# The real DFT's symmetry in both Fourier mixers of a hybrid diffusion step

**Trace summary.** One profiled execution on the slowest core, in us unless ns is written; L12 is line 12 of the kernel. 1 busy time (PEld: TensorE's weight loads), 2 busy tenths in 40 slices (PEclk: granted clock), 3 DMA queues, 4 the chain that ended last, 5 costly groups with the idle time before them and its releaser, 6 DMA issues.

```text
span 3126.8 us, 46036 instructions
## 1 busy us (share of the span) xinstructions
PE 2755.8 (88%) x17344; PEld 2663.9 (85%) x17344; DVE 1636.7 (52%) x2448; ACT 919.5 (29%) x1247; POOL 946.0 (30%) x420
## 2 busy tenths in 40 slices
PE   3887999997399999978898987999999697999997
PEld 3676999996299999977887886999999487999997
DVE  7667636465875574654433335736655525323235
ACT  3112323233232232332322223323223322323232
POOL 2014333333543333332110113333333213333332
PEclk9998999998699999989988888999999898999999
DMA  7332424343033343321110111424433101222221
GB/s 254 101 121 95 145 92 144 127 138 105 27 115 121 114 149 113 132 71 65 41 41 28 36 46 40 154 101 135 146 116 121 62 21 50 72 74 74 74 74 68
DMA packets 83942, 297.48 MB, mean 95 GB/s; under 512 B 10048, under 2 KB 11520, under 8 KB 83456
## 3 DMA queue, kind: packets, MB, share of 16 engines
q1 hardware_dynamic: 78336, 285.25, 27.2%
q10 hardware_dynamic: 5504, 10.79, 1.0%
HBM read 293.07 MB, written 2.93 MB: 95 GB/s over the span
## 4 chain that ended last, share of the span: by engine, by line
PE 78%; DVE 13%; ACT 3%; issue 3%; DMA 1%; POOL 1%; ACTq 0%; DVEq 0%; SPq 0%; POOLq 0%
PE acc L443 75%; DVE rows L1185 2%; DVE rows L1163 2%; PE sacc L443 2%; DVE rows L1154 1%; DMA raw<-in_stream 1%; DVE products L1261 1%; DVE rows L1248 1%; DVE pt_lo L1206 1%; PE sacc L462 1%; PE acc L700 1%; POOL w_lo L344 0%; DVE scratch L1405 0%; DVE x L1239 0%; POOL h_lo L354 0%
## 5 line engine op out<-in xcount | busy, mean ns | idle before, releaser
L344 POOL TENSOR_TENSOR w_lo<-raw,w_hi 128x1024 fp32r<-128x1024 f32 (+2 forms) x336 | 815.7, 2428 | 2021.1 <-ACT w_hi L790 2021.1
L443 PE MATMUL acc<-h_hi,w_hi 128*128 128x322 f32 x3408 | 802.9, 317 | 152.4 <-POOL h_lo L354 76.1
L443 PE MATMUL acc<-h_lo,w_hi 128*128 128x322 f32 x3408 | 798.1, 316 | 0.0
L443 PE MATMUL acc<-h_hi,w_lo 128*128 128x322 f32 x3408 | 792.1, 314 | 0.0
L443 PEld LDWEIGHTS acc<-h_hi,w_hi 128*128 128x128 f32 x3408 | 583.6, 192 | 171.4 <-issue 113.3
L790 ACT ACTIVATE w_hi<-raw 128x1024 fp32r<-128x1024 f32 (+2 forms) x336 | 350.2, 1043 | 1060.6 <-PE acc L443 1008.3
L443 PEld LDWEIGHTS acc<-h_lo,w_hi 128*128 128x128 f32 x3408 | 587.9, 193 | 0.0
L443 PEld LDWEIGHTS acc<-h_hi,w_lo 128*128 128x128 f32 x3408 | 587.8, 193 | 0.0
L1261 DVE SCALAR_TENSOR_TENSOR products<-raw,cond 128x1024 f32<-128x1024 f32 x372 | 474.2, 1315 | 18.3 <-ACT cond L1101 8.6
L1239 DVE SCALAR_TENSOR_TENSOR x<-acc,mod,x 128x128 f32 (+1 forms) x360 | 136.4, 434 | 453.3 <-PE acc L443 453.3
L1307 DVE SCALAR_TENSOR_TENSOR conv<-acc,conv_w,conv 128x644 f32<-128x644 f32 x176 | 156.6, 890 | 399.3 <-ACT conv L893 292.7
(11 more groups left out here) (155 smaller groups left out, 2540.7 us busy)
## 6 DMA issues: line engine op xcount, KB each, us to landing
raw<-in_stream SPq DMA_DIRECT2D x544, 512.0 KB, 3.3
x<-in_x ACTq DMA_DIRECT2D x8, 322.0 KB, 10.2
out_y<-y ACTq DMA_DIRECT2D x8, 322.0 KB, 3.0
cond<-in_cond ACTq DMA_DIRECT2D x2, 1024.0 KB, 6.3
inv_count<-in_inv_count ACTq DMA_DIRECT2D x1, 1328.0 KB, 6.3
rows<-in_rope ACTq DMA_DIRECT2D x1, 644.0 KB, 4.7
conv_w<-in_conv_w ACTq DMA_DIRECT2D x4, 88.0 KB, 2.0
cache<-in_cache ACTq DMA_DIRECT2D x1, 320.0 KB, 2.9
```

The costliest lines, as they stand in the source:

```text
L344: nc.gpsimd.tensor_tensor(lo, raw[slot][:, 0:raw_size], hi.bitcast(f32), ALU.subtract).then_inc(unit_done[slot], 1)
L443: done = nc.tensor.matmul(o, lhs[lp], r, start=first and z == 0, stop=last and z == 2)
```

**Old kernel.**

- time, median of 3 runs: 3132.05 us (3123.4 to 3132.64)
- the profiled execution: span, first to last instruction (no time of its own is known): 3126.8 us
- PE busy: 2755.8 us, 88% of the span
- DVE / ACT / POOL busy: 1636.7 / 919.5 / 946.0 us
- read from HBM: 293.07 MB, 95 GB/s over the span

**Reference program.**

```python
def fourier_mix(h, w_out):
    B, T, D = h.shape
    hg = h.astype(jnp.float32).reshape(B, T, N_FOURIER_GROUPS, FOURIER_GROUP)
    f = jnp.fft.fftn(hg, axes=(1, 3), norm='ortho').real
    return f.astype(h.dtype).reshape(B, T, D) @ w_out
```

**Patch.** Since the input is real, the cosine part of a DFT is even and the sine part odd, so half the frequencies give all. The channel table has 256 columns for each group (128 cosines, the middle frequency, 127 sines) in place of 512. The token tables have 258 latent and 66 context columns for the even part, 256 and 64 for the odd. All tables fit in three units. The stages become:

- *Stage 1*: ten products (two pairs of groups by five token tiles), each 12 matmuls of 256 columns. The middle frequency of each group is copied apart into `nyquist`.
- *Stage 2*: nine products (`folded`), each 12 matmuls of 256 or 258 columns and three of 64 or 66.
- *Stage 3*: the projection: for each of eight output chunks m, 15 matmuls of 324 columns into an even part and 12 of 320 into an odd part. The weights are folded on the chip: a `near` unit holds two halves of the rows, a `far` unit their mirror, and DVE adds and subtracts them in place (`near_unit`) before ACT rounds and POOL cuts.
- `update_folded` adds the even and the odd part to `x` in eight pieces, four of which run backwards over the token columns.

Four results can be open at a time (`strip`). In layer 0 PE does 24 of the 32 late modulations (12 during the norm, 4 in stages 1 and 2, 8 in stage 3) and DVE 8.

```diff
+    units = [("table", j) for j in range(TABLE_UNITS)]
...
+        units += pe[:12]
+        for j in range(4):
+            units += [dve[2 * j], dve[2 * j + 1], pe[12 + j]]
+    units.append(("nyquist", 0))
+    for m in range(KC):
+        units += [("near", m), ("far", m)] + ([("pe", MODS - LAST_PE + m)] if late else [])
...
+        def strip(i, size=512):
+
+            return acc[i // 2 % 2][:, i % 2, 0:size]
...
+                if late:
+                    pe.wait_ge(ada_biased, 1)
+                    for j in range(12):
+                        modulation(late[j], j)
...
+                for m in range(KC):
+                    wait_unit(near[m])
...
+                    if last:
...
+                        modulation(last[m], m)
...
+                def near_unit(m):
+
+                    act.wait_ge(w_near, n.near + m + 1)
+                    act.wait_ge(unit_done[far[m] % SLOTS], far[m] // SLOTS + 1)
+                    if m >= 2:
+                        act.wait_ge(result_ready, base + m - 1)
+                    split_unit(near[m], w_hi[m % 2][:], UNIT)
...
+                for m in range(KC):
+                    if m + 2 < KC:
+                        near_unit(m + 2)
+                    else:
+                        round_ring(m + 2 - KC, n.unit // SLOTS + 1, base + m + 1)
+                    act.wait_ge(result_taken, base + m + 1)
+                    square(x[:, m, :])
...
+                spans = ((0, 0, CTX, SEQ_COS, SEQ_SIN), (1, LAT0, LAT, 0, 0))
...
+                for z, x0, size, e0, o0 in spans:
+                    half = size // 2
+                    add(x[:, m, x0:x0 + half + 1], even[:, e0:e0 + half + 1], gates[z][0])
+                    done = add(x[:, m, x0 + size - 1:x0 + half:-1], even[:, e0 + 1:e0 + half], gates[z][0])
+                done.then_inc(x_near, 1)
...
+                def near_unit(m):
...
+                    dve.wait_ge(raw_ready[a_], 16 * (near[m] // SLOTS + 1))
+                    dve.wait_ge(raw_ready[b_], 16 * (far[m] // SLOTS + 1))
+                    nc.vector.tensor_tensor(raw[a_][:, 0:4 * P], raw[a_][:, 0:4 * P], raw[b_][:, 0:4 * P], ALU.add
+                                            ).then_inc(w_near, 1)
...
+                for m in range(KC):
+                    update_folded(layer, m, base)
+                    if m + 2 < KC:
+                        near_unit(m + 2)
+                    dve.wait_ge(summed, n.squared + m)
+                    add_square(row(SUM), n.squared + m, summed)
```

More of the change, by code:

```diff
@@ new lines, in fnet @@
+            def fnet(layer):
+                r0, u0 = n.result, n.unit
+                late = [u0 + u for u in fnet_place(layer, "pe", 0, MODS - LAST_PE)]
+                last = [u0 + u for u in fnet_place(layer, "pe", MODS - LAST_PE)]
+                near = [u0 + u for u in fnet_place(layer, "near")]
+                table = [u0 + u for u in fnet_place(layer, "table")]
+                if late:
+                    pe.wait_ge(ada_biased, 1)
+                    for j in range(12):
+                        modulation(late[j], j)
+                chan = [[tables[p][:, CHAN_AT + k * GROUP:CHAN_AT + (k + 1) * GROUP] for k in range(2)] for p in range(2)]
+                wait_unit(table[0])
+                for pair in range(2):
@@ L545, in fnet @@
                     for t in range(5):
+                        i = 5 * pair + t
                         first = 0 if t == 0 else LAT0 + P * (t - 1)
[L548 to L559, removed]
@@ L587, in pool_mix @@
+                n.result = base + KC
+                n.unit += len(fnet_units(layer))
+                n.squared += KC
             def pool_mix():
@@ L937, in fnet @@
-                project(more=product_mods(layer))
-                after_project(n)
+                for j in range(TABLE_UNITS):
+                    table(j)
+                norm(layer, SH1, SC1, lambda c: c % 2 == 0)
+                act.wait_ge(nyquist_cleared, 2 * (layer > 0) + 2)
+                for i in range(STAGE1):
+                    f, z = stage1_of(0, i % 5, i // 5)
+                    take(n.result + i, [(f, strip(i)), (z, nyquist_of(strip(i)))])
+                    if layer and i in (4, 6, 8):
+                        (nyquist_unit, lambda: near_unit(0), lambda: near_unit(1))[i // 2 - 2]()
@@ new lines, in fnet @@
+                for j in range(FOLDED):
+                    size = stage2_size(j)
+                    take(n.result + STAGE1 + j, [(folded[0][:, j, 0:size], strip(STAGE1 + j, size))])
+                if not layer:
+                    nyquist_unit()
+                    near_unit(0)
+                    near_unit(1)
+                n.result = base
+                n.unit += len(fnet_units(layer))
+                for m in range(KC):
[5 more added lines that the diff above has]
+                    square(x[:, m, :])
@@ L940, in pool_mix @@
+                n.near += KC
+                n.result += KC
+                n.squared += KC
             def pool_mix(layer):
```

403 lines of the change are left out of this document (251 added, 152 removed).

**After the run.** New time over old: 0.9693, so faster.

The changed kernel takes 3031.02 us (median of 4 runs, 3025.22 to 3035.01) against 3127.73 us beside it (4 runs, 3121.61 to 3132.64): 0.9693 of the time, with an interval of 0.9674 to 0.9711. That is faster, and inside the range of 2975 to 3042. The profiled execution took 3025.22 us with a span of 3023.4, so 103.4 us of span went, where the sum had 124 (by the medians it is 96.7).

The account below looks back on a forecast made before the run. PE was taken as the bound, holding 78% of the chain. Gains of 60.7 us in layer 0 and 63.3 in layer 3 made 124 us, so 3132.05 - 124 = 3008 us; range 2975 to 3042.

Parts of the forecast that it names:

- the sum: Whole kernel: layer 0 gains 60.7 us and layer 3 63.3, together 124 us off the span.
- the new waits: Mainly stage 3 and the passage into it: some 40 us of the saved work goes into waiting.
- The norm's cover: Norms: table cuts end before DVE multiplies; layer 0's norm ends near 72.8 us against 80.8, layer 3's 2449.2 against 2457.0.
- the passage: Layer 0, between stages 2 and 3: PE stands until first weights are ready, 10 us after stage 2.
- the collision of add and cut: Stage 3: DVE's add of the square waits for POOL's cut, ending 0.69 us after it; period 8.3 us a chunk.
- the forward price of reversed pieces: Stage 3 update: backward pieces cost the forward rate, about 1 ns a column; double would add 0.65 us a chunk.
- rival without collision: Stage 3: the square doesn't meet the cut, layer 3 takes 5.85 us a chunk; 2972 to 2993 us, chance 0.17.
- The 0.12 us for 256 columns: Stages 1 and 2: assumed PE time of one 256-column matmul, for which no row existed; bounds 0.116 and 0.146.
- PE now does 12 modulation units first, at 6.99 / 4 = 1.75 us each: Layer 0, before stage 1: nine units back to back from 59.3 us end at 75.1, later than the norm.
- the slot ring: Layer 0, stage 3: a far unit reuses the previous near unit's slot; cut, DMA, fold, round make 8.4 us a chunk.
- the forecast's own range: Whole kernel: the forecast case itself, 2993 to 3022 us, chance 0.55.
- the slower rival: Stage 3 slower from double-priced reversed pieces, or PE's clock falls, also in stages 1 and 2; 3020 to 3045 us, chance 0.24.

Follow-up runs that it names:

- e2_square_first: Against the changed kernel, ACT squares row m before rounding unit m+2 in stage 3; 3017.83 us.
- e1_short_mods: Against the changed kernel, seven of eight matmuls left out of each of PE's twelve modulation units in layer 0's norm; 3004.97 us.
- e3_ring_order: Against the changed kernel, far weight halves streamed before near ones, and PE's last modulation of a step done before that step's product; 3018.87 us.

**Why the prediction was right, and where it was not.**

**Right.** PE's work in the transforms fell as worked out, and the new waits ate the gain in stage 3: 7.91 us a step in layer 3, twice what PE needs. From the first multiply to the last add of the square, layer 3 takes 2396.45 to 2504.97, 108.5 us, where the earlier trace rows make 174.7 and the forecast 111.4. The norm's cover, the passage (10.7 us for 10), the collision of add and cut, the forward price of reversed pieces: all stand in the trace, and the collision by e2_square_first. Its rival without collision was worked out rightly too, 5.85 us for 6.0, but did not occur. Some of this is luck. The 0.12 us for 256 columns came true (95.95 to 96.19 above is two), though the line through 322 and 512 columns that it is said to come from gives 0.127.

**The step that failed** is "PE now does 12 modulation units first, at 6.99 / 4 = 1.75 us each": a mis-read row. A unit leaves 16 records, the row was two units, and it is 3.42 us at the clock that PE has there. Stage 1 of layer 0 starts 36.0 us after the norm's first multiply instead of 17.8: 18.2 us. e1_short_mods gave 19.4 us back. In stages 1 to 3, where a unit takes 1.84 to 1.95 us, the 1.75 is nearly right, but by luck: half of a price at the lower clock is about the price at the higher one.

**Two terms of layer 0 mis-sized.** Stages 1 and 2 took 45.5 us for 41.8, in which 2 stood for a low clock at the start and DVE, not PE, was to be last in stage 1. PE is busy for 43.33 of the 45.5, and 12 of them lie at the lower clock: the first 5.2, and 3.4 each from 109.6 and from 123.3, where windows give 0.50 and 0.51. At half speed that is about 6 us lost, an estimate from these numbers that covers the 3.7. Stage 3 took 73.9 us to the end of the last add (219.99 + 0.83) for 68.4, since the slot ring was counted with one wait, cut to transfer, where PE's modulation behind each product holds a second slot; e3_ring_order removed both.

**The account.** Layer 0 takes 54.74 to 220.82, 166.1 us instead of 198.9, a gain of 32.8 where 60.7 was forecast; layer 3 gains 66.2 where 63.3 was. The other 4.4 of the 103.4 us lie outside the two layers, 2.4 of them ahead of layer 0's first multiply; their cause is open. So the time lies outside the forecast's own range (2993 to 3022) and in that of the slower rival (3020 to 3045), most of whose reasons did not occur: reversed pieces cost the single price, and stage 3 of layer 3 was shorter than forecast. Only its low clock in stages 1 and 2 came true, in part, in layer 0. That 2975 to 3042 held owes something to luck: its upper end was set for other reasons than the misread row.

**What to carry to other kernels.**

Before a duration is divided by a count, calibrate the records on a group whose work is known (six units, 48 matmuls, 96 records), and take a price from rows that have the clock of the place where it will be paid. When the bound engine's work is halved, write down every loop that then closes (buffers of w, slots of the ring, order on each engine) with its latency: here buffer loop, collision and slot ring lay within 3 us a step of each other (6.0, 7.9 and some 9 us), so removing one showed the next, and only edits to all of them let PE or DVE set the step again. A queue order that was harmless behind a busy PE is worth a new look: three reorderings and a new split of the modulations gave another 52 us without any work saved.

**What was not expected of the hardware.**

TensorE stayed at its lower clock through 41.09 us of 2-column modulation matmuls without a wait, and did so in the profiled executions with 512-column matmuls of 3.76 us (fp32) or 2.05 us (fp32r) after each 3.41 us unit; 24 such fp32r matmuls in a row raised it, and the modulations after them let it fall again. An fp32 matmul leaves two records in the trace (48 matmuls, 96 records). DVE's `scalar_tensor_tensor` writes and reads x backwards at the forward rate (0.47 us for 255 columns either way).
